# Attention: two steps' probabilities are added on VectorE, and TensorE multiplies the sum with ones

## What was changed

VectorE adds the two tiles of a pair of steps into a new bf16 tile `psum2`. TensorE multiplies only that tile with ones, in the next pair's turn (`sums_of(i - 2)`), ahead of the next pair's product with the values. The exponential that overwrites a tile also waits for the addition that read it. Bank 4 and bank 5 are taken and released apart, so that the copies `num` and `den` are events of their own, and `den` comes one pair later. One of the two `rsq` tiles moves to make room, and the output projection's items may start at the earliest two steps later.

```diff
@@ -467,7 +467,8 @@
         self.den = self.sb("den", a0 + 28672, 512, F32)
         self.convT = self.sb("convT", e0, 4 * S, BF16)
         self.P = [self.sb("pt", e0 + 16384 + k * 2048, 1024, BF16) for k in range(PN)]
-        self.rsq = [self.sb("rsq", e0 + 24576 + k * 1024, 512, BF16) for k in range(2)]
+        self.rsq = [self.sb("rsq", o, 512, BF16) for o in (e0 + 24576, p0 + 10272)]
+        self.psum2 = self.sb("psum2", e0 + 25600, 1024, BF16)
         self.at = [self.sb("at", t0 + k * 2048, 512, F32) for k in range(8)]
         self.z = self.sb("z", p0, S + 2, F32)
         self.num = self.sb("num", p0 + 8224, 512, F32)
@@ -958,7 +959,7 @@
         def fill():
             for it in fill_items(li):
                 if it[0] == "o" and it[2] == 0:
-                    while self.n_loop < 64 * (it[1] + 1) + 8:
+                    while self.n_loop < 64 * (it[1] + 1) + 10:
                         yield "pause"
                 m = 0
                 while bank_busy():
@@ -993,22 +994,30 @@
             qt, j, kc = steps[i]
             pe.wait_ge(self.act_done, ("P", li, i + 1))
             if kc == 0:
-                self.take([4, 5], ("pv", li, qt, j))
+                self.take([4], ("pv", li, qt, j))
             if i in (0, 4, 8, 12):
                 pe.wait_ge(self.act_done, ("vT", li, i // 4))
             for k in (kc, kc + 1):
                 pt = self.P[(i + k - kc) % PN]
                 for g in range(2):
-                    pe.mm(self.bank(4, 512, g * 64, g * 64 + 64), self.vT[:, k * 128 + g * 64:k * 128 + g * 64 + 64],
-                          pt[:, g * 512:g * 512 + 512], k == 0, k == 15)
-            for k in (kc, kc + 1):
-                pt = self.P[(i + k - kc) % PN]
-                for g in range(2):
-                    ins = pe.mm(self.bank(5, 512, g * 64, g * 64 + 64), self.ones[:, 0:64],
+                    ins = pe.mm(self.bank(4, 512, g * 64, g * 64 + 64), self.vT[:, k * 128 + g * 64:k * 128 + g * 64 + 64],
                                 pt[:, g * 512:g * 512 + 512], k == 0, k == 15)
             ins.then_inc(self.mm_done.h, self.mm_done.mark(("PV", li, i), ("PV", li, i + 1)))
             if kc == 14:
                 self.ev_note(("pv", qt, j))
+
+        def sums_of(i):
+
+            qt, j, kc = steps[i]
+            if kc == 0:
+                self.take([5], ("dn", li, qt, j))
+            pe.wait_ge(self.vec_done, ("psum", li, i))
+            for g in range(2):
+                ins = pe.mm(self.bank(5, 512, g * 64, g * 64 + 64), self.ones[:, 0:64],
+                            self.psum2[:, g * 512:g * 512 + 512], kc == 0, kc == 14)
+            ins.then_inc(self.mm_done.h, self.mm_done.mark(("DEN", li, i)))
+            if kc == 14:
+                self.ev_note(("den", qt, j))
 
         def fills(n):
 
@@ -1036,6 +1045,8 @@
                     credit += 1.1 / 0.216
             n = int(credit)
             credit -= n
+            if i:
+                sums_of(i - 2)
             if i % 16 == 0 and i:
 
                 back = fills(n)
@@ -1046,6 +1057,7 @@
             credit += min(back, 8)
         self.n_loop = 1000
         self.now += 2
+        sums_of(LOOPS - 2)
         sums()
         m = 0
         for _ in f:
@@ -1424,6 +1436,7 @@
                 act.wait_ge(self.mm_done, ("S", li, i))
                 if i >= PN:
                     act.wait_ge(self.mm_done, ("PV", li, i - PN))
+                    act.wait_ge(self.vec_done, ("psum", li, (i - PN) // 2 * 2))
                 ins = act.act(self.P[i % PN][:, :], self.ps[:, bk[0] * 512:bk[0] * 512 + 1024], AF.Exp,
                               bias=self.cst[:, 1 + li // 2:2 + li // 2], scale=0.125)
                 ins.then_inc(self.act_done.h, self.act_done.mark(("P", li, i), *self.freed(("S", li, i))))
@@ -1792,9 +1805,19 @@
         end = int(self.end_now[li] - ATT[li]) + 1
         for i in range(-1, end + 1):
             self.now = ATT[li] + i
+            if 0 < i < LOOPS and i % 2:
+                self.vec_psum(li, i - 1)
             for key in self.events.get(self.now - 1, []):
                 self.vec_event(li, key)
             self.side.run(self.now)
+
+    def vec_psum(self, li, i):
+
+        dve = self.dv
+        dve.wait_ge(self.act_done, ("P", li, i + 1))
+        if i:
+            dve.wait_ge(self.mm_done, ("DEN", li, i - 2))
+        self.vdid(dve.tt(self.psum2[:, :], self.P[i % PN][:, :], self.P[(i + 1) % PN][:, :], ALU.add), ("psum", li, i))
 
     def vec_event(self, li, key):
         dve = self.dv
@@ -1852,14 +1875,17 @@
         elif kind == "pv":
             qt, j = key[1], key[2]
             dve.wait_ge(self.mm_done, ("PV", li, (qt * 4 + j) * 16 + 15))
-            if qt == 0 and j == 0:
-
-                dve.wait_ge(self.pool_done, ("ra", li, "k", 3))
-            else:
+            if qt or j:
                 n = qt * 4 + j - 1
                 dve.wait_ge(self.vec_done, ("att", li, n // 4, n % 4))
-            self.vdid(dve.copy(self.den[:, :], self.bank(5)), ("den", li, qt, j))
             self.vdid(dve.copy(self.num[:, :], self.bank(4)), ("num", li, qt, j), *self.freed(("pv", li, qt, j)))
+        elif kind == "den":
+            qt, j = key[1], key[2]
+            dve.wait_ge(self.mm_done, ("DEN", li, (qt * 4 + j) * 16 + 14))
+            if qt == 0 and j == 0:
+
+                dve.wait_ge(self.pool_done, ("ra", li, "k", 3))
+            self.vdid(dve.copy(self.den[:, :], self.bank(5)), ("den", li, qt, j), *self.freed(("dn", li, qt, j)))
             self.side.add(self.vec_quotient(li, qt, j, self.now))
         elif kind == "o":
             tt, d = key[1], key[2]
@@ -1870,7 +1896,7 @@
             if tt == 2:
                 dve.wait_ge(self.pool_done, ("x", li, "o", 0, d))
             if tt == 3:
-                dve.wait_ge(self.mm_done, ("PV", li, LOOPS - 1))
+                dve.wait_ge(self.mm_done, ("DEN", li, LOOPS - 2))
                 dve.wait_ge(self.pool_done, ("ra", li, "q", 3, 3))
                 if d == 6:
                     dve.wait_ge(self.vec_done, ("om", li, 1, 7))
```

More of the change, by code:

```diff
@@ L1854, in vec_event @@
             dve.wait_ge(self.mm_done, ("PV", li, (qt * 4 + j) * 16 + 15))
+            if qt or j:
+                n = qt * 4 + j - 1
+                dve.wait_ge(self.vec_done, ("att", li, n // 4, n % 4))
+            self.vdid(dve.copy(self.num[:, :], self.bank(4)), ("num", li, qt, j), *self.freed(("pv", li, qt, j)))
+        elif kind == "den":
+            qt, j = key[1], key[2]
+            dve.wait_ge(self.mm_done, ("DEN", li, (qt * 4 + j) * 16 + 14))
             if qt == 0 and j == 0:
                 dve.wait_ge(self.pool_done, ("ra", li, "k", 3))
-            else:
-                n = qt * 4 + j - 1
-                dve.wait_ge(self.vec_done, ("att", li, n // 4, n % 4))
-            self.vdid(dve.copy(self.den[:, :], self.bank(5)), ("den", li, qt, j))
-            self.vdid(dve.copy(self.num[:, :], self.bank(4)), ("num", li, qt, j), *self.freed(("pv", li, qt, j)))
+            self.vdid(dve.copy(self.den[:, :], self.bank(5)), ("den", li, qt, j), *self.freed(("dn", li, qt, j)))
             self.side.add(self.vec_quotient(li, qt, j, self.now))
```

## The program it belongs to

```python
def one_block(q_blk):  # (B,Q_BLOCK,Hkv,G,D)
    s = jnp.einsum('bqhgd,bkhd->bhgqk', q_blk, k, preferred_element_type=jnp.float32) * scale
    p = jax.nn.softmax(s, axis=-1).astype(v.dtype)
    return jnp.einsum('bhgqk,bkhd->bqhgd', p, v)
...
conv_out = gate_b * dwconv3(gate_c * conv_in, conv_w)       # (B,S,512)
return jnp.concatenate([attn_out, conv_out], axis=-1) @ w_out
```

## Baseline

| | before |
|---|---|
| median of 3 runs | 3046.13 us (3044.85 to 3494.47) |
| span of the profiled execution, slowest core | 3040.1 us (cores 3030.3 to 3040.1) |
| TensorE busy | 2845.5 us (94%) |
| VectorE busy | 1919.4 us (63%) |
| ScalarE busy | 1691.8 us (56%) |
| GpSimd busy | 1323.4 us (44%) |
| products with ones of `pt`, 128x512 | x1024, 155.1 us busy |
| exponentials into `pt`, 128x1024 | x512, 539.0 us busy, 1111 ns each |

### Its profile

One profiled execution on the slowest core, in us unless ns is written; L12 is line 12 of the kernel. 1 busy time (PEld: TensorE's weight loads), 2 busy tenths in 40 slices (PEclk: granted clock), 3 DMA queues, 4 the chain that ended last, 5 costly groups with the idle time before them and its releaser, 6 DMA issues.

```text
span 3040.1 us, 44041 instructions; the slowest of 8 cores (3030.3 to 3040.1 us)
## 1 busy us (share of the span) xinstructions
PE 2845.5 (94%) x18520; PEld 1606.6 (53%) x18520; DVE 1919.4 (63%) x2419; ACT 1691.8 (56%) x2207; POOL 1323.4 (44%) x1180
## 2 busy tenths in 40 slices
PE   4999988999999999999978999989999999999996
PEld 1333324666665665666632333256666666566664
DVE  4556665838577684837464576677484857767382
ACT  3677765536554555635446777834455555454342
POOL 4302365617455462525251125474372744545251
PEclk8999999999999999999989999999999999999998
DMA  6111323666556564666612022256674656657683
GB/s 166 42 18 32 63 41 57 113 106 115 97 99 110 87 116 77 111 111 104 113 34 49 15 49 49 42 84 117 105 120 83 112 96 98 109 107 137 112 143 87
DMA packets 73589, 268.11 MB, mean 88 GB/s; under 512 B 7856, under 2 KB 7984, under 8 KB 73392
## 3 DMA queue, kind: packets, MB, share of 16 engines
q0 software_dynamic: 61632, 241.20, 46.9%
q1 hardware_dynamic: 11760, 24.10, 2.5%
HBM read 498.05 MB, written 8.39 MB: 167 GB/s over the span
## 4 chain that ended last, share of the span: by engine, by line
PE 71%; DVE 17%; ACT 6%; DMA 2%; POOL 2%; issue 2%; SPq 0%; DVEq 0%; ACTq 0%; POOLq 0%
PE ps L250 71%; DVE tmp L264 8%; DVE hT L264 3%; ACT pt L256 1%; DVE at L264 1%; ACT tmp L255 1%; DMA xT<-xT 1%; ACT L256 1%; POOL at L260 1%; ACT ps L256 1%; POOL xT L260 1%; DVE ev L264 1%; ACT ps L255 1%; DVE hf L276 1%; DVE xT L264 0%
## 5 line engine op out<-in xcount | busy, mean ns | idle before, releaser
L250 PE MATMUL ps<-hT,w 128*128 128x344 bf16 (+3 forms) x9536 | 1535.3, 319 | 40.6 <-DMA w<-w_up 12.1
L250 PEld LDWEIGHTS ps<-hT,w 128*128 128x128 bf16 x9536 | 916.0, 98 | 627.1 <-issue 54.4
L264 DVE SCALAR_TENSOR_TENSOR tmp<-ps,prm,tmp 128x682 f32<-128x682 f32 (+4 forms) x1056 | 968.3, 927 | 371.5 <-ACT tmp L255 351.6
L255 ACT ACTIVATE tmp<-ps,prm 128x682 f32<-128x682 f32 (+4 forms) x528 | 436.3, 829 | 603.4 <-PE ps L250 601.6
L250 PE MATMUL ps<-act,w 128*128 128x342 bf16 (+5 forms) x4224 | 650.9, 310 | 19.4 <-DVE act L264 14.9
L256 ACT ACTIVATE pt<-ps,cst 128x1024 bf16<-128x1024 f32 x512 | 539.0, 1111 | 171.6 <-PE ps L250 171.5
L250 PEld LDWEIGHTS ps<-act,w 128*128 128x128 bf16 x4224 | 414.0, 98 | 230.3 <-DVE act L264 16.9
L260 POOL TENSOR_TENSOR act<-tmp,tmp 128x682 bf16<-128x682 f32 (+4 forms) x252 | 413.5, 1641 | 172.9 <-ACT tmp L255 171.4
L296 POOL DMA_DIRECT2D w<-w_up x264 | 152.5, 577 | 437.2 <-PE ps L250 395.6
L255 ACT ACTIVATE sqa<-ps 128x340 bf16<-128x340 f32 (+3 forms) x192 | 87.3, 455 | 391.7 <-PE ps L250 391.6
L255 ACT ACTIVATE tmp<-tmp 128x682 f32<-128x682 f32 (+4 forms) x264 | 201.8, 765 | 27.5 <-DVE tmp L264 27.3
(11 more groups left out here) (116 smaller groups left out, 2275.0 us busy)
## 6 DMA issues: line engine op xcount, KB each, us to landing
w<-w_up POOLq DMA_DIRECT2D x264, 512.0 KB, 5.6
w<-w_dn POOLq DMA_DIRECT2D x96, 704.0 KB, 7.3
w<-w_out POOLq DMA_DIRECT2D x32, 512.0 KB, 5.1
w<-w_in POOLq DMA_DIRECT2D x22, 512.0 KB, 5.8
xT<-xT SPq DMA_DIRECT2D x3, 2048.0 KB, 8.4
cos<-cosT SPq DMA_DIRECT2D x13, 256.0 KB, 2.7
wp<-w_pool POOLq DMA_DIRECT2D x6, 512.0 KB, 5.9
yT<-xT SPq DMA_DIRECT2D x8, 343.5 KB, 2.8
```

Source lines behind the costliest of these rows:

```text
L250: return self.ride(self.e.matmul(out, lhsT, rhs, start=start, stop=stop), last)
L255: return self.ride(self.e.activation(out=out, in_=in_, func=func, scale=scale), last)
L264: return self.ride(self.e.scalar_tensor_tensor(out=out, in0=in0, scalar=scalar, in1=in1, op0=op0, op1=op1), last)
```

## Expected

TensorE was taken to bound the attention stages, with ScalarE nearly as full in the last 56 pairs. -50 us for removed products + 25 us taken back = -25 us, so 3021 us, between 2994 and 3062 us.

## Timing with the edit

Slower: a run takes 1.9% more time than it did.

| | before | after |
|---|---|---|
| median | 3046.37 us | 3107.43 us |
| ratio | 1 | 1.0191, 95% interval 1.0165 to 1.0216 |
| span of the profiled execution | 3040.1 us | 3095.5 us |
| last product with the values, first stage | 481.6 us | 504.1 us |
| last product with the values, second stage | 1974.9 us | 2031.3 us |

The kernel became slower by 0.0191 x 3046 = 58 us. Executions in which one die ran clearly longer than the other at a lower clock are left out of every ratio here; in two of the four that are left of the kernel after (3107 and 3121 us) one die still had a clock of 0.95 to 0.96 against 0.96 to 0.97, and by the other two (3095 and 3097 us) the loss is 50 us and not 58. Nearly the whole loss lies in the two attention stages: the first ends 22.5 us later, the second starts 26.4 us later (1635.7 against 1609.3 us) and ends 56.4 us later, and the span grew by 55.4 us.

What follows compares the result with a forecast made beforehand.

Steps and rivals of the forecast that it cites:

- The removed products: Attention stages: half of 1024 products with ones go, 45 to 50 us off where TensorE limits, 50 us in all.
- a pair of steps late in a stage: Last 56 pairs: ScalarE nearly as full, two 2.12 us exponentials per pair of about 2.45 us; little more than 5 us gained.
- The length of an addition: VectorE's 256 added 128x1024 additions: 0.65 us each if bf16 goes two at a time, 1.2 us if not.
- the rival that the prediction named, a slow addition: Attention stages: at 1.2 us an addition VectorE has 242 us against TensorE's 222; kernel near 3085 us; no separate chance given.
- The stalls: VectorE's in-order work delays additions, exponentials, then TensorE: 20 us taken back, plus 5 us around 360 to 400 us.

## Afterwards

### Why the prediction was wrong

It said 3021 us and at most 3062 us, and the kernel took 3107 us (3095 to 3121 us).

**The main cause.** VectorE's own work sets the pace in some stretches of the attention stages, and the additions made these longer and more. With all 256 additions made but awaited by nobody, the kernel took 3073 to 3076 us, against 3013 to 3015 us without them: 61 us for occupancy alone. TensorE's idle time until VectorE's other results went from 38 us to 77 us between these two kernels. Halving the products with ones gave back only 34 us. What is left of the measured loss, 58 + 34 - 61 = 31 us, is put down to the waits for the additions; it is 23 us if the two shortest executions of the changed kernel (3095 and 3097 us) are taken, by which the loss is 50 us.

**The removed products: right in kind, too large.** It reckoned 50 us, with TensorE as the only limit for some 200 of the 256 pairs. With the additions left out and all else changed, the kernel gained 34 us. With half of the products gone, TensorE is idle for 38 us in place of 27 us until a result of VectorE, 7.6 us of it until the copy of the denominators, which the change puts one pair later. How much of the missing 16 us is this later copy was not tested. (It also took a pair of steps late in a stage as 2.45 us long, where its own rows have the exponentials 2.60 us apart; the term is small.)

**The length of an addition: right.** It took 0.65 us if bf16 goes two at a time, and 1.2 us if not. The median was 0.692 us for 128x1024 elements, and 0.424 us in a kernel with additions of 128x512, (692 - 424)/512 = 0.52 ns an element. The Trainium skill, in "VectorE: DVE Perf Modes", section "The perf-mode tier table", says that a tensor_tensor on bf16 in SBUF runs in the 2x mode; these numbers agree. So the rival that the prediction named, a slow addition, is not what happened, though the loss came on that side.

**The mean of an addition: overlooked.** It was 0.826 us, 211.5 us in place of 256 x 0.692 = 177 us. The longest took 8.91 us. Around it in the timeline of the kernel after (start and length in us, engine, what it does, idle time before):

```profile
1920.42 1.05 POOL L260 TENSOR_TENSOR sq<-evh 128x512 bf16<-128x512 f32 x1
...
1920.74 8.91 DVE L260 TENSOR_TENSOR psum<-pt,pt 128x1024 bf16<-128x1024 bf16 x1 [1.79 <-PE ps L250]
...
1925.86 1.25 POOL L260 TENSOR_TENSOR xT<-xT,at 128x512 f32<-128x512 f32 x1
1927.08 2.03 POOL L260 TENSOR_TENSOR hT<-xT 128x512 bf16<-128x512 f32 x2
...
1929.69 2.12 ACT L256 ACTIVATE pt<-ps,cst 128x1024 bf16<-128x1024 f32 x2 [7.32 <-DVE psum L260]
```

GpSimd runs one tensor operation after another from 1920.42 to 1929.11 us, and the addition, begun 0.32 us after the first of them, ends 0.54 us after the last. TensorE sat idle for 6.85 us before its next product with the sum. The Trainium skill, in "SBUF — State Buffer", section "SBUF: two separate sides", says that a VectorE instruction with two inputs in SBUF and a GpSimd instruction that reads SBUF exclude each other from a shared port pair for their whole length. The rows agree in that the addition ends only when GpSimd pauses, and they show it waiting through eight GpSimd instructions in a row. No run here took GpSimd's work away, so what these meetings cost in all is not measured; the additions' own lengthening over their median is 211.5 - 177 = 34 us of VectorE's time.

**The stalls: the step that failed.** The prediction took VectorE from 149.56 to about 200 us of work in 222 us, near 90%, and allowed 25 us for stalls, a figure with no sum behind it. The work was foreseen well (202.55 us in 240 us), the price was not. It compared sums over a long window, though VectorE's work comes in clumps: a convolution chain, a copy of both banks, reciprocals, eight scalings. In 28 of 83 stretches of 10 us of the kernel after (before: 11 of 75) VectorE is at least 90% busy, and TensorE is busy for 7.7 us of 10 in these on average, for 3 to 7 us in the worst, and for 9.1 us in the others. A clump holds the copies that free TensorE's banks and, new, the addition on which the exponentials four steps on depend: in one place ScalarE waited 4.52 us for an addition of 0.62 us that stood behind four scalings and a reciprocal. The measured price of these two is 61 + 31 = 92 us (84 us by the two shortest executions), where 25 us were allowed.

**Slack was no cure.** With a second sum tile 17 us came back, and with six tiles of exponentials besides, 15 us (9 and 7 us by the two shortest executions of the changed kernel). With the six tiles ScalarE stopped waiting for the additions, and TensorE went on waiting for them, 62.8 us in place of 62.0 us. Relieving VectorE while every wait stayed gave 33 us without the reciprocals and 27 us with additions of half the width, on another chip and to within some 12 and 17 us; that this is more than the slack gave is not shown. No run changed the order of VectorE's program, so what a better place for the additions would bring is open.

**The clock: overlooked.** From 400 to 480 us TensorE's granted clock was 1.00 before and 0.85 after. Where TensorE had stood idle, it went on at the lower of its two levels for a while: two products with the sum took 0.64 us at 439.40 us, after 3.69 us of idling, and 0.41 us at 445.43 us. Over the whole span TensorE's idle time grew from 194.6 to 261.7 us, and its busy time fell by only 11.7 us, though that of the products with ones fell by 45.5 us: the other products were busy for some 34 us longer, and what the clock cost is within that. No run separated it from the idling, as each gap brings both.

### What to carry to other kernels

Work moved from a full engine (TensorE) to one that is 62% busy (VectorE) isn't free: look at that engine in stretches as short as the buffers can bridge (here two pairs, some 5 us), and at what stands ahead of the new instruction in its program. Test such a move first with the new work left out, and then with it done and awaited by nobody: here 3014 and 3075 us. More buffering could hardly bring the whole change below the second of these, which was already above the kernel before (3046 us). A new instruction with two SBUF inputs on VectorE is also priced by what GpSimd runs at that moment, and a link between three engines (ScalarE, VectorE, TensorE) in place of two should stand on an engine that has slack in every stretch, which is advice and was not tested here.

### What the runs showed of the hardware

A VectorE addition with both inputs in SBUF, 0.69 us in the median, took 8.91 us while GpSimd ran without a gap. The kernel before has it as well:

```profile
381.09 7.94 DVE L264 SCALAR_TENSOR_TENSOR qT<-num,den 128x512 bf16<-128x512 f32 x1
381.80 1.25 POOL L260 TENSOR_TENSOR xT<-xT,at 128x512 f32<-128x512 f32 x1
...
389.69 0.61 PE L250 MATMUL ps<-convT,w 128*128 128x512 bf16 x1 [8.80 <-DVE evh L276]
```

TensorE waited 8.80 us for a copy behind it. Halving the additions' width left the longest at 8.85 us, so such a length isn't set by the instruction's own size. With the reciprocals left out the additions were longer, 230.2 us busy in place of 211.5 us; why is not shown.
